# x's four input transfers move from SyncE's queue of weights to the head of ScalarE's queue

**Profile.** How to read it: one execution, slowest core, us unless ns; L and a number is a source line. 1 busy time by engine, 2 the same in 40 slices (tenths; PEclk the granted TensorE clock), 3 DMA queues, 4 the chain that set the end, 5 groups by cost and what they waited for, 6 DMA issues and landing times.

```text
span 3306.7 us, 51352 instructions
## 1 busy us (share of the span) xinstructions
PE 3250.7 (98%) x19964; PEld 2889.8 (87%) x19964; DVE 2105.9 (64%) x2263; ACT 1587.6 (48%) x1903; POOL 97.5 (3%) x39
## 2 busy tenths in 40 slices
PE   8999999999999999999999999999899999999997
PEld 7999988888888888888888887998888888888886
DVE  6676677666665547656555547766886556555577
ACT  5445556555444335444444435446544444444355
POOL 0000200000000100000000000000110000000001
PEclk9999999999999999999999999999999999999999
DMA  8555555666665555655665554754456666565553
GB/s 262 175 153 167 189 166 172 191 192 188 185 191 190 188 188 159 197 186 189 184 191 190 188 187 134 223 153 122 141 160 196 185 190 186 182 197 185 191 168 128
DMA packets 321884, 595.78 MB, mean 180 GB/s; under 512 B 18292, under 2 KB 42004, under 8 KB 321748
## 3 DMA queue, kind: packets, MB, share of 16 engines
q1 hardware_dynamic: 313872, 587.27, 56.9%
q10 hardware_dynamic: 7876, 6.63, 0.7%
HBM read 591.70 MB, written 2.13 MB: 180 GB/s over the span
## 4 chain that ended last, share of the span: by engine, by line
PE 95%; DVE 3%; ACT 1%; issue 1%; POOL 0%; DMA 0%; ACTq 0%; DVEq 0%; POOLq 0%
PE acc L616 26%; PE acc L618 25%; PE acc L621 24%; PE acc L656 5%; PE acc L658 5%; PE acc L659 5%; DVE wl L1610 1%; PE acc L552 1%; ACT wh L1071 0%; PE acc L673 0%; DVE HF L2309 0%; PE acc L853 0%; PE acc L854 0%; PE acc L855 0%; PE acc L760 0%
## 5 line engine op out<-in xcount | busy, mean ns | idle before, releaser
L1610 DVE TENSOR_TENSOR wl<-raw,wh 128x1024 fp32r<-128x1024 f32 x1112 | 1385.0, 1255 | 1013.8 <-ACT wh L1071 1012.4
L1071 ACT ACTIVATE wh<-raw 128x1024 fp32r<-128x1024 f32 x1112 | 1165.7, 1057 | 1297.1 <-PE acc L621 1025.0
L618 PEld LDWEIGHTS acc<-OPR,wl 128*128 128x128 f32 x4992 | 940.1, 188 | 207.3
L616 PE MATMUL acc<-OPR,wh 128*128 128x512 f32 x2658 | 1040.5, 397 | 19.2 <-DVE wl L1610 11.8
L618 PE MATMUL acc<-OPR,wl 128*128 128x256 f32 x4992 | 1010.7, 279 | 0.0
L621 PE MATMUL acc<-OPR,wh 128*128 128x512 f32 x2334 | 924.8, 396 | 0.0
L616 PEld LDWEIGHTS acc<-OPR,wh 128*128 128x128 f32 x2658 | 505.2, 190 | 38.4 <-issue 14.3
L618 PEld LDWEIGHTS acc<-HR,wl 128*128 128x128 f32 x2208 | 414.8, 188 | 95.0
L616 PE MATMUL acc<-HR,wh 128*128 128x512 f32 x1138 | 447.1, 396 | 1.0 <-DVE HF L1624 1.0
L618 PE MATMUL acc<-HR,wl 128*128 128x256 f32 x2208 | 439.7, 278 | 0.0
L621 PEld LDWEIGHTS acc<-OPR,wh 128*128 128x128 f32 x2334 | 438.2, 188 | 0.0
(11 more groups left out here) (353 smaller groups left out, 2083.4 us busy)
## 6 DMA issues: line engine op xcount, KB each, us to landing
raw<-in_w_up SPq DMA_DIRECT2D x176, 512.0 KB, 4.4
raw<-in_ff_w_gate SPq DMA_DIRECT2D x176, 512.0 KB, 3.7
raw<-in_ff_w_up SPq DMA_DIRECT2D x176, 512.0 KB, 4.4
raw<-in_ff_w_down SPq DMA_DIRECT2D x176, 512.0 KB, 3.9
raw<-in_w_in SPq DMA_DIRECT2D x170, 512.0 KB, 4.1
raw<-in_w_down SPq DMA_DIRECT2D x88, 512.0 KB, 3.8
raw<-in_w_out SPq DMA_DIRECT2D x64, 512.0 KB, 3.8
raw<-in_w_ple_gate SPq DMA_DIRECT2D x32, 512.0 KB, 3.8
```

The source lines that it names most:

```text
L616: pe.matmul(acc[:, b + t, :], wh[:, s, col:col + P], x, start=first, stop=False)
L618: mm = pe.matmul(acc[:, b + t, 0:T], wl[:, s, col:col + P], x[:, 0, :], start=False, stop=last and t % 2 == 0)
L1071: act.activation(wh[:, s, :], raw[:, s, :], ACT.Copy).then_inc(hi_done, 1)
L1610: dve.tensor_tensor(wl[:, s, :], raw[:, s, :], wh[:, s, :].bitcast(F32), ALU.subtract)\
```

**Timings so far.**

| what | value |
|---|---|
| time, median of 3 runs | 3308.14 us (3307.93 to 3308.61) |
| profiled execution, own time | 3308.55 us |
| its span | 3306.7 us |
| granted TensorE clock, mean | 0.996 |
| TensorE busy | 3250.7 us, 98% of the span |
| VectorE busy | 2105.9 us, 64% |
| ScalarE busy | 1587.6 us, 48% |
| moved by DMA | 595.78 MB, mean 180 GB/s |

**Reference program.**

```python
def first_block(x, mem, w_in, w_out, g_mix, ...):
    ...
        h = rms_norm(x, g_mix[l])
        qa, ka, va, qb, kb, vb, qc, kc, vc = jnp.split(h @ w_in[l], cuts, axis=-1)
    ...
        x = x + mixed @ w_out[l]
        x = x + memory_cross_attention(rms_norm(x, g_cross[l]), rms_norm(mem, g_mem[l]),
                                       w_cq[l], w_ckv[l], w_co[l])
        x = x + conv_glu_ffn(rms_norm(x, g_ffn[l]), w_up[l], conv_w[l], conv_b[l], w_down[l])
    return rms_norm(x, g_final)
...
def reference(...):
    x = first_block(x, mem, w_in, ...)
    return second_block(x, p_2, ...)
```

**Patch.** SyncE's queue now holds weights alone. ScalarE issues x's first quarter, then `vec`, then x's other three quarters, and then the six small transfers that it issued before. What is computed, and the semaphores that are waited for, are the same.

```diff
@@ block.sync
-            def load_x(g):
-                sp.dma_start(X[:, 4 * g:4 * g + 4, :], a["x"].rearrange("(c p) t -> p c t", p=P)[:, 4 * g:4 * g + 4, :])\
-                  .then_inc(x_in[g], 16)
-
...
                         w, first = weight(c), col(c, i)
-                        if name == "w_in" and c == 0 and u < 4:
-                            load_x(u)
                         src = w[u * rows:(u + 1) * rows, bass.ds(first, width)]
@@ block.scalar
+            def load_x(g):
+                act.dma_start(X[:, 4 * g:4 * g + 4, :], a["x"].rearrange("(c p) t -> p c t", p=P)[:, 4 * g:4 * g + 4, :])\
+                  .then_inc(x_in[g], 16)
+
+            load_x(0)
             act.dma_start(vec[:, :], a["vec"]).then_inc(vec_loaded, 16)
+            for g in (1, 2, 3):
+                load_x(g)
             act.dma_start(SM[0:24, 56:57], a["gate_b"]).then_inc(gb_loaded, 16)
```

**Effect.** About level: a run takes 0.15% more time than it did.

The changed kernel took 3314.1 us (median of 20 runs) against 3308.61 us for the kernel before in the same measurement: 5.5 us more, a ratio of 1.0015 with a 95% interval of 1.0009 to 1.0021. The profiled execution took 3314.11 us, its span is 3312.3 us (3306.7 us before).

What follows compares the result with a forecast made beforehand. The prediction took TensorE to bound the kernel, so only its start could move the end. It summed 3308.1 + 1.2 (ScalarE's longer issuing) + 0.3 (shared bandwidth) = 3309.6 us, range 3307.0 to 3312.0.

Steps and rivals of the forecast that it cites:

- The side: Whole kernel: slower, 3309.6 us forecast from 3308.1 us; chance of faster by over 0.2% 0.03.
- the band of 0.2%: Whole kernel: time within 0.2% of the kernel before, chance 0.92; slower by over 0.2% 0.05.
- The start alone can act on the end: TensorE: the change acts only through its start, 10.00 us before, or a new gap right behind that.
- ScalarE's issues go at 0.63 us each, so 11 end at 7.6 us: ScalarE at the start: 11 issues instead of 7 end 2.2 us after x's first quarter lands; 1.2 us counted.
- The discount from 2.2 to 1.2 us: ScalarE's issues: later ones may go faster, as SyncE has only four at the start; 1.2 of 2.2 us counted.
- The first weights share the bandwidth with x: 0.3 us: Start: the first weight transfer goes out with x's first quarter, whose landing comes 0.3 us later.
- ScalarE's shorter waits for weights are worth nothing: ScalarE: its 4.7 us of waiting for weights behind x get shorter; TensorE has no gap there, so nothing counted.
- The strongest slower case: First tens of microseconds: long issue tail and x's later quarters landing late open TensorE gaps, together 7 us, for 3315 us.

**Why the prediction was too small.**

**Forecast: 1.5 us slower, within 0.2%, range 3307.0 to 3312.0 us. Measured: 5.5 us slower, 3314.1 us.** The side was right, and so was the band of 0.2% (5.5 of 3308.6 us is 0.17%), but the size was 3.7 times the forecast and lay outside the range.

**The main cause: one issue of 4.04 us on the engine that has to start the work.** In the changed kernel ScalarE issued x's four quarters and vec by 4.48 us, and its next issue, the 96 bytes of the small constant gate_b, then took until 8.55 us. Only at 10.88 us was it done with the other five, while x's first quarter had landed near 6.2 us (0.76 us plus 5.4 us). With the two small transfers behind x exchanged, the other one was held, for 3.79 us, in place of gate_b. With the six small ones issued by SyncE none was held, and the first matmul came at 11.46 us instead of 15.53 us; the time fell from 3314.1 to 3310.14 us. With x's three later quarters put back on SyncE, ScalarE's longest issue was 0.66 us and the time 3309.91 us.

**Point by point.**

- *The start alone can act on the end, for TensorE has no gap behind it.* Right. The span behind the first matmul was 3296.7 us before and 3296.8 us after.
- *ScalarE's issues go at 0.63 us each, so 11 end at 7.6 us; 2.2 us after the landing, of which 1.2 us are counted.* This is the step that failed. The pace was a mean over issues behind few packets. (A packet is what the profile counts as one piece of a transfer: 528 for a quarter of x, 144 for vec, 272 for a unit of weights.) Ten of the eleven kept the pace: from 0.76 to 10.88 us less the 4.04 us of gate_b is 0.61 us each. The one left, gate_b, behind 4 x 528 + 144 = 2256 packets, of which 174 had been moved by 4.50 us, was held. The discount from 2.2 to 1.2 us rested on half of the present issues running beside one of SyncE; in the trace of the kernel before all seven do, and with fewer such neighbours the others came no faster. The profile of the kernel before has the same hold: SyncE's fourth weight unit, issued at 5.17 us behind 2928 packets of which 604 had been moved, took 2.56 us to issue (the lines: that issue; ScalarE's queue after the change to 4.50 us; SyncE's queue before it to 5.17 us; packets, MB, share):

```profile
L454 SPq DMA_DIRECT2D raw<-in_w_in x1: 2555/2555/2555, 5.2 to 5.2; - x1
...
q10 hardware_dynamic: 174, 0.18, 12.0%
...
q1 hardware_dynamic: 604, 0.68, 37.7%
```

  There it cost nothing, because SyncE does nothing here but issue transfers and its next slot came free only at 9.86 us. The timeline shows that issue merged with twelve later ones, and I read over it. ScalarE is the engine on which the same hold is paid in full.
- *The first weights share the bandwidth with x: 0.3 us.* Right in kind, too small, and a term is missing: the wait for vec, which now stands behind x's first quarter. That quarter landed near 6.2 us against 5.38 us before, and vec at 8.1 us against 4.2 us. The lines show the four quarters, before and after; the least is the first quarter's:

```profile
DMA to landing us min/median/max: 4.6/8.8/12.0
...
DMA to landing us min/median/max: 5.4/11.0/12.4
```

  With the six small transfers on SyncE this late data is worth 1.46 us: ScalarE began 0.94 us later than in the kernel before and waited 0.53 us for vec, and the first matmul came at 11.46 instead of 10.00 us. Turning the order round did not help: with vec ahead of x's first quarter too, vec was there near 4.4 us, x's first quarter only at 8.43 us, the first matmul came at 13.05 us and the time was 3313.54 us (some 2 us of it from a longer stretch of TensorE's lower clock far behind the start). In the changed kernel the late data lie in the shadow of ScalarE's issues, which add the other 4.07 us. Of those 4.07 us some 3.5 us are the hold itself: with gate_b at the 0.53 us that it took on SyncE ScalarE would have been done 3.5 us sooner, an estimate.
- *ScalarE's shorter waits for weights are worth nothing.* Right. Its 4.7 us of them in the first 30 us are gone, and what lies behind the first matmul took the same 3296.7 and 3296.8 us.
- *The strongest slower case: gaps in TensorE's first tens of microseconds, 3315 us.* The time came close to it by luck: there was no gap, and the delay lies wholly ahead of the first matmul. (Nor do x's later quarters stand behind ScalarE's small transfers, as that case had it; they are issued ahead of them.)

**Where the bytes went.** The two queues in the changed kernel from 3.3 to 8.1 us (packets, MB, share of 16 engines; q10 is ScalarE's, q1 SyncE's):

```profile
DMA packets 1277, 1.86 MB, mean 387 GB/s; under 512 B 64, under 2 KB 687, under 8 KB 1277
...
q10 hardware_dynamic: 783, 0.91, 53.5%
q1 hardware_dynamic: 494, 0.95, 52.2%
```

The queues moved nearly the same number of bytes, 0.91 and 0.95 MB. A queue of its own gave x no precedence: half of what moved were weights that ScalarE could not use before x. In the kernel before, x's first quarter stood ahead of the weights on their queue, and vec had the other one nearly to itself. That the weights beside it are what made x's first quarter late is argued from these bytes; no run held the weights back.

The Trainium skill, in "DMA: Bandwidth & Descriptors", section "Queues, rings and completion order", says that each DMA engine takes turns between the queues for which it has work, a packet at a time. The trace agrees in that both queues moved throughout; their shares came out nearly equal in bytes (0.91 and 0.95 MB) and not in the profile's packets (783 and 494), which the section doesn't settle. The same page, section "Issuing engines are not separate DMA queues", says that issuing from several engines only saves issue time, "usually small relative to the DMA itself". For x's first quarter it is so here, 0.50 us of issue against 5.4 us to the landing. For gate_b it is not: the issue of 96 bytes took 4.04 us, and the measurement decides.

**What stays open.** What a queue takes before it holds its engine was not tried. The number of transfers alone is not it, nor are bytes alone. In the kernel before, SyncE's issue of x's last quarter took only 0.65 us, with six transfers and 2.7 MB waiting ahead of it; in the changed kernel gate_b was held with five transfers and 2.2 MB ahead. Packets fit so far, 1996 waiting against 2082, but no run was made to test them.

**What to carry to other kernels.**

An issue is work of the engine that makes it, and behind a long queue it can take microseconds (4.04 us here): keep bulk loads off the queue of the engine that must start computing, or let it issue nothing after them. Before pricing a moved issue by the mean of the old ones, look for the single longest issue on the queue that holds the bulk; where its engine is idle anyway, that row costs nothing, and after the move it may cost everything. To get one transfer first, put it first on the queue that the others share; on a queue beside them it got half of the bytes here.

**What the runs showed of the hardware that I had not expected.**

- An issue of a DMA was held for 2.4 to 4.0 us in each of the four places where its own queue had 2082 to 2324 packets waiting: 4.04 us (2082) and 3.79 us (2117) on ScalarE's queue behind four quarters of x and vec, 2.56 us (2324) on SyncE's in the kernel before, 2.39 us (2120) on SyncE's when three quarters of x and three units of weights stood there. The longer holds don't go with the longer queues. With the six small transfers on SyncE, six issues on that other queue, in the same stretch, took 0.37 to 0.53 us.
- ScalarE's table load, 1.28 us, ran beside a wait for data: with the issues out of the way it started with x's landing at 6.39 us, while the first use of vec came at 8.20 us.
- Behind the same 5.02 us without a matmul TensorE's granted clock stayed at 0.50 (1.2 GHz) for 2.9 us in one profiled execution and for 6.0 us in another.
